# x on ScalarE's DMA queue ahead of the constants, the weight stream first on SyncE's

### Which function is being tuned?

```python
h = rmsnorm(x, norm_g)
proj = h @ w_in                       # 2048 x N_IN, split in 12 parts
y_a = mla_branch(...)  * silu(z_a)    # latent attention, 8 heads
y_b = pool_branch(u_b, pool_w, pool_scale) * silu(z_b)
y_c = gla_branch(...)  * silu(z_c)    # gated linear attention, 4 heads
p = einsum('bsnw,nwd->bsnd', stack([y_a, y_b, y_c]), w_branch)
merged = sum(sigmoid(gates + b_merge) * p, axis=branch)
return rmsnorm(x + merged @ w_out, final_norm)
```

### What was edited?

The two transfers of x are issued by ScalarE, ahead of its seven constants; SyncE's first transfer is the first slot of w_in. Nothing else differs: the same bytes, tiles, semaphores and waits.

```diff
         @block.sync
         def _(sp):
-            for tb in range(TB):
-                sp.dma_start(x_tok[:, tb, :], x[tb * P:(tb + 1) * P, :]).then_inc(x_landed[tb], 16)
             for s, (name, k) in enumerate(STREAM):
...
         def _(act):
             fn = nc.scalar.activation
 
+            for tb in range(TB):
+                act.dma_start(x_tok[:, tb, :], x[tb * P:(tb + 1) * P, :]).then_inc(x_landed[tb], 16)
             act.dma_start(const, consts).then_inc(const_landed, 16)
             act.dma_start(gain, gains).then_inc(gains_landed, 16)
             act.dma_start(row_in, rows).then_inc(rows_landed, 16)
```

### What does the profiler show before the change?

One profiled execution on the slowest core, in us unless ns is written; L12 is line 12 of the kernel. 1 busy time (PEld: TensorE's weight loads), 2 busy tenths in 40 slices (PEclk: granted clock), 3 DMA queues, 4 the chain that ended last, 5 costly groups with the idle time before them and its releaser, 6 DMA issues.

```text
span 492.1 us, 4903 instructions; the slowest of 8 cores (488.9 to 492.1 us)
## 1 busy us (share of the span) xinstructions
PE 330.2 (67%) x2256; PEld 148.0 (30%) x2256; DVE 41.4 (8%) x87; ACT 35.0 (7%) x63; POOL 31.3 (6%) x81
## 2 busy tenths in 40 slices
PE   0999999877785564635979265666659534555555
PEld 0955556544452121202324221112127210111001
DVE  0610000000004000000001000001511101010000
ACT  2100010000003000000020000001620000000000
POOL 0078400000001000000000000000000000000000
PEclk9979999999988875756677565556878857678756
DMA  8999999999999999999999999999999999999992
GB/s 238 318 341 332 351 332 337 344 343 337 342 348 339 334 360 348 337 345 341 352 346 334 354 334 336 336 351 336 340 343 326 329 347 340 340 346 332 344 323 95
DMA packets 13479, 162.99 MB, mean 331 GB/s; under 512 B 1529, under 2 KB 2942, under 8 KB 6542
## 3 DMA queue, kind: packets, MB, share of 16 engines
q1 hardware_dynamic: 12832, 162.27, 96.9%
q10 hardware_dynamic: 626, 0.40, 0.4%
HBM read 162.41 MB, written 0.26 MB: 331 GB/s over the span
## 4 chain that ended last, share of the span: by engine, by line
DMA 50%; PE 30%; issue 18%; ACT 1%; POOL 0%; POOLq 0%; SPq 0%; DVE 0%; DVEq 0%; ACTq 0%
DMA ring<-w_in_dram 41%; PE bank L451 5%; PE bank L411 5%; DMA ring<-mla_w_uv_dram 4%; PE bank L426 4%; DMA ring<-w_branch_dram 4%; PE bank L378 2%; PE bank L419 2%; PE bank L360 2%; DMA x_tok<-x_dram 2%; PE bank L445 1%; PE bank L396 1%; PE bank L532 1%; PE bank L424 1%; PE bank L610 1%
## 5 line engine op out<-in xcount | busy, mean ns | idle before, releaser
L451 PE MATMUL bank<-ring,h_own 128*32 128x512 f32 x384 | 78.6, 888 | 0.0
L445 PE MATMUL bank<-h_all,ring 128*16 128x256 f32 x32 | 14.8, 559 | 68.1 <-DMA ring<-w_in_dram 68.1
L411 PE MATMUL bank<-ring,h_all 128*128 128x512 f32 x64 | 37.9, 675 | 11.6 <-DMA ring<-w_in_dram 11.6
L451 PEld LDWEIGHTS bank<-ring,h_own 128*32 128x32 f32 x384 | 22.4, 156 | 39.3 <-issue 38.6
L645 PE MATMUL bank<-ring,h_all 128*32 128x512 f32 x112 | 22.6, 950 | 17.2 <-DMA ring<-w_out_dram 16.7
L426 PE MATMUL bank<-h_all,ring 128*128 128x256 f32 x128 | 31.9, 392 | 0.0
L447 PE MATMUL bank<-ring,h_own 128*32 128x256 f32 x128 | 27.3, 579 | 0.0
L426 PEld LDWEIGHTS bank<-h_all,ring 128*128 128x128 f32 x128 | 23.0, 189 | 9.1 <-issue 6.6
L445 PEld LDWEIGHTS bank<-h_all,ring 128*16 128x16 f32 x32 | 2.0, 102 | 78.3 <-DMA ring<-w_in_dram 74.9
L360 PE MATMUL bank<-ring,ycT 128*32 128x512 f32 x64 | 13.8, 1013 | 13.0 <-DMA ring<-w_branch_dram 13.0
L378 PE MATMUL bank<-rstd_diag,x_tok 128*128 128x128 f32 x64 | 10.2, 339 | 12.1 <-DVE rstd_diag L770 12.1
(11 more groups left out here) (190 smaller groups left out, 263.6 us busy)
## 6 DMA issues: line engine op xcount, KB each, us to landing
ring<-w_in_dram SPq DMA_DIRECT2D x16, 3592.0 KB, 25.4
ring<-w_in_dram SPq DMA_DIRECT2D x16, 2592.0 KB, 21.6
ring<-w_branch_dram SPq DMA_DIRECT2D x12, 2048.0 KB, 24.7
ring<-w_out_dram SPq DMA_DIRECT2D x7, 2048.0 KB, 27.4
ring<-w_in_dram SPq DMA_DIRECT2D x8, 1024.0 KB, 23.7
ring<-mla_w_uq_dram SPq DMA_DIRECT2D x4, 768.0 KB, 21.4
x_tok<-x_dram SPq DMA_DIRECT2D x2, 1024.0 KB, 9.7
ring<-mla_w_ukT_dram SPq DMA_DIRECT2D x1, 2048.0 KB, 31.3
```

Source lines behind the costliest of these rows:

```text
L411: mm(bank[tb], tokens, w[:, LORA:2 * LORA], start=first, stop=end)
L445: mm(bank[LR_BANK][0:G_RANK, 0:SEQ], w[:, 0:G_RANK], hT[:, kt, :], start=first, stop=end)
L451: last = mm(bank[GATE_BANKS[n]][group(j), :], h_own[:, kt, :], w[:, at:at + NCOL], start=first, stop=end)
```

### What were the times without the change?

| | |
|---|---|
| time, median of 3 | 494.01 us (493.84 to 494.49) |
| the profiled execution | 493.89 us, span 492.1 us (slowest core; cores 488.9 to 492.1) |
| TensorE busy | 330.2 us (67%) |
| VectorE, ScalarE, GpSimd busy | 41.4, 35.0, 31.3 us |
| DMA | 162.99 MB, mean 331 GB/s |

### Did it help?

Run time went up by 4.8%.

The change cost 24.6 us: 518.40 us (median of 5, 516.66 to 519.78) against 493.84 us for the kernel before in the same comparison. The ratio that the comparison gives is 1.0484 (1.0455 to 1.0514); the two medians divided give 1.0497, inside that interval. The forecast was 515.5 us, 506 to 521.

The account below looks back on a forecast made before the run. The prediction took the weight stream, moved by the DMA engines, to bound the kernel. It added the start-up's idle loss to the old time, 494.0 + 21.5 = 515.5 us, range 506 to 521.

Parts of the forecast that it names:

- What bounds the kernel: Whole kernel: the weight stream bounds it, DMA engines at 9 tenths in nearly every slice; lost transfer time is not won back.
- The main cause: Start-up DMA queues: they alternate packet by packet, so x, x, const and gain each take about one slot of w_in.
- The order within the queue: ScalarE's in-order queue: const, needed by the first diagonal, and gain, needed by the first eviction, sit behind all of x.
- The sizes: Start-up landings: x near 14 and 26 us, const near 34, gain near 38 to 42.
- The rest of the start-up: From gain's landing to slot 0 used up: 23.7 us as before, or 1 to 2 us less, ending at 61 to 66.
- The idle stretch: DMA engines after the first four slots: idle from about 42 us until the fifth slot is issued, some 18 to 24 us.
- The slack: Start-up: slot 0 is used up at 38.0 us, engines have work until roughly 42 us, some 4 us to spare.
- The case against it: Start-up queues share by bytes: x in at about 16.5 us, gain at 18, slack swallows 4 us, time 494; faster 0.01, within 0.2% 0.04.

### Why was the prediction right?

**What bounds the kernel.** It was said that the weight stream does, and that stream time lost at the start stays lost. So it was: the DMA engines moved 1 GB/s from 44 to 66 us where the kernel before moved 345, the hole is worth 25.6 us of stream, the profiled span grew by 24.6 us, and in 200 to 300 us both kernels move 344 GB/s.

**The main cause.** It was said that two queues take turns by packet and not by byte, so that each transfer of 128 rows on ScalarE's queue lasts about as long as a slot of w_in (128 rows, 2.65 MB) opposite it. That is the cause of the loss. In the changed kernel both queues had 140 packets served in 28 to 36 us, with 2.57 MB on SyncE's and 0.16 MB on ScalarE's, and the 14 KB of gains landed 42.3 us after their issue. In the first 5 us 33 packets of w_in were served and 23 of x, long before the 128 rows of the first slot were through, so the turns are not whole transfers. With w_in's first four slots fetched in eight pieces each, in rows of 2.6 KB in place of 20.7 KB, and every transfer left in its queue and its order, the gains landed after 14.0 us and the kernel took 503.5 us where the kernel before took 501.0, a ratio of 1.0054 in place of 1.0484. The Trainium skill, page "DMA: Bandwidth & Descriptors", section "Queues, rings and completion order", says that each DMA engine goes round its queues by packet, and that it drains a whole packet, typically 9 to 17 descriptors, before it switches. The trace agrees with turns by packet. It does not agree with turns of 9 rows or more here: 9 rows on each of the 16 engines are more than the 128 rows of the first slot, so x would have waited for all of them, but the first row of x started at 3.01 us, when 16 rows of w_in had started. The measurement decides.

**The order within the queue.** It was said that const and gain are stuck behind all of x. True, but it is not why the time was lost: with const and gain ahead of x on ScalarE's queue and w_in opposite, x landed last and the kernel took 527.6 us (ratio 1.0542). With x left on ScalarE's queue and only const and gain put in front of w_in on SyncE's it took 501.6 us (ratio 1.0003). What costs is that the four transfers stand opposite w_in, in whatever order. The same page of the Trainium skill, section "Issuing engines are not separate DMA queues", says that issuing from several engines saves only the issue time, which is usually small; here SyncE's first slot was issued 0.9 us earlier (0.73 against 1.61 us), and nothing of that is seen in the time. What the choice of engine did do here was to decide which transfers took turns with each other, and that cost 24.6 us.

**The sizes.** Landings were forecast near 14, 26, 34 and 38 to 42 us; the engines that wait for them went on at 17.0, 27.8, 36.4 and 44.5. This is the term that was mis-sized, for the gains by 2.5 us against the top of its range. Two things in the traces go that way. The forecast took 315 GB/s, the mean of the first 60 us, and had the 13.0 MB in after 41 us; but the kernel before moved only 301 GB/s over its first 40 us (217 in the first 10), and at 301 GB/s the 13.0 MB take 43 us. And a transfer has landed only when the last of the 16 engines is through with its share: in the packet records of the changed kernel the 16 closing packets of the first half of x ended from 14.8 to 16.5 us, those of the second half from 25.3 to 27.3, those of const from 33.8 to 35.8. The forecast is near the first of them, and the kernel waits for the last. The rest of the start-up, from the gains to the end of slot 0, was forecast at 21.7 to 22.7 us and took 22.3. So slot 0 was used up at 66.8 us, past the 61 to 66 said. The idle stretch was forecast at 18 to 24 us and cost 25.6 us of stream. The forecast of 515.5 us came out 2.9 short of 518.4, inside its range.

**The slack.** It was said that the start-up has some 4 us to spare before the stream runs dry. No run measured its size. An earlier start-up won nothing: with slot 0 used up at 34.1 us (only const and gain on SyncE's queue, ahead of w_in) and at 35.6 us (x there too) instead of 38.0 the ratios were 1.0003 and 0.9987, neither different from 1. Past the slack the delay was paid: in the kernel the queued work ended at about 43 us and slot 0 at 66.8, 23.8 us later, and the span grew by 24.6. No run put the end of slot 0 between 38 and 43 us, so that a delay within the slack is free is argued and not shown.

**The case against it.** Turns by byte would have had the gains in at 18 us and the time at 494. The equal packet counts (140 and 140 with 2.57 and 0.16 MB in 28 to 36 us) and the run with small rows of w_in rule it out.

### What carries over to other kernels?

The two DMA queues of this kernel shared by rows, not by bytes. So put small or urgent transfers opposite other small ones, or in front of the bulk stream in its own queue, never opposite a stream of long rows. When a buffer ring is filled ahead, ask how long the prefetched bytes last (here 13 MB, 43 us) and whether its first consumer can free a buffer before that. Beyond that point the delay was paid about one for one here (23.8 us of it, 24.6 us of span); finishing earlier won nothing. Moving an issue to an idle engine is not a neutral act, since it changes what every later transfer of that queue competes with.

### What was not expected?

Cutting w_in's rows eightfold cost little: 306 GB/s against 339 in 20 to 30 us, about a tenth, and the gains landed after a third of the time.

With x, const and gain all at the front of SyncE's queue x came no earlier. The 256 rows of const and gains stood ahead of it, and in the first 5 us that kernel moved 87 GB/s against 148 in the kernel before; the second half of x was in at 13.7 us, against 12.8.

TensorE's granted clock fell in the changed kernel's start-up. The engine stood still from 42.9 to 46.1 us, waiting for the second diagonal. The clock was 0.78 in 44 to 46 us and 0.50, the lower of its two levels (1.2 of 2.4 GHz), in the next three windows of 2 us; in 52 to 54 us it was 1.00 again.

```profile
38.00:42.00 4.00, 4.00 (x22) 4.00 (x22) 0.00 (x0) 0.00 (x0) 0.00 (x0) 1.00 0.95 323
...
46.00:48.00 2.00, 1.91 (x9) 1.94 (x10) 1.68 (x5) 0.00 (x0) 1.59 (x6) 0.50 0.00 0
48.00:50.00 2.00, 2.00 (x11) 2.00 (x11) 0.81 (x2) 0.00 (x0) 1.67 (x4) 0.50 0.00 0
...
52.00:54.00 2.00, 2.00 (x20) 2.00 (x20) 1.52 (x4) 0.00 (x0) 1.73 (x4) 1.00 0.00 0
```

At 0.50 the trace has 11 matmuls of this size in 2 us, at 1.00 in 52 to 54 us it has 20. But the first matmuls after the long wait for const were as slow at a granted clock of 1.00: they started every 0.21 us from 36.8 to 41.6 us and every 0.11 us from there on. The kernel before does the same from 12.1 to 17.8 us. So 32 matmuls took 6.60 us at the low clock and 6.15 us when they began at 1.00, and a granted clock of 1.00 did not mean full speed right after a wait. None of this adds to the 24.6 us: from the first gained eviction to the end of slot 0 the changed kernel took 22.3 us, the kernel before 23.8.
